# Three moves in a hybrid decoder layer: squares' sums behind scaled chunks, result rows stored from ScalarE's queue, a second buffer for the MLP input

## What was changed

At the start, the raw chunks 12 to 15 of the second half come ahead of the second half's sums, four of these sums are interleaved with the 16 scaled chunks, and the other eleven follow z's first-half eviction; TensorE's ones-product of that sum moves from behind g's tile to behind z's. The first pass's result rows are stored by ScalarE's queue, and SyncE's queue keeps the loads, the hidden values' loads standing at rows 19, 23, 26, 29 of the loads (before: after the loads of rows 14, 19, 24, 29). The second half of the MLP input has a buffer of its own in F's first half, free once h's first half is stored; the two halves' stores are counted apart.

```diff
--- before.py
+++ after.py
@@ -147,7 +147,7 @@
     aa = sb(A0, [128, 32, 264], BF16, "aa")
     pB = sb(A0, [128, 8, 4, 256], BF16, "pB")
     pA = sb(P0, [128, 8, TP], BF16, "pA")
-    u2s = sb(P0, [128, 16, 512], FP16, "u2s")
+    u2s = [sb(P0, [128, 16, 512], FP16, "u2s0"), sb(F0 + 16384, [128, 16, 512], FP16, "u2s1")]
 
     def at_piece(at, name):
         return sb(at, [128, 512], F32, name)
@@ -280,7 +280,7 @@
         rowU_in = [semaphore(f"rowU{i}") for i in range(4)]
         raw_in = {"H": semaphore("rawH_in"), "U": semaphore("rawU_in")}
         st_out = [semaphore(f"st_out{i}") for i in range(4)]
-        u2_kept = semaphore("u2_kept")
+        u2_kept = [semaphore(f"u2_kept{i}") for i in range(2)]
         h_kept = [semaphore(f"h_kept{i}") for i in range(4)]
         f_kept = [semaphore(f"f_kept{i}") for i in range(7)]
         out_kept = semaphore("out_kept")
@@ -421,7 +421,7 @@
                             ones_sum(("NM",), mss, "act", 7, 16)
                     for (kind, t), w in zip(RAW, held):
                         raw_tile(kind, 1, w)
-                        if kind == "g":
+                        if kind == "z":
                             e.wait_ge(dve_done, T.at("dve", "a0", 1, 15))
                             ones_sum(("N1", 0, 1), xacc[1], "act")
                     e.wait_ge(dve_done, T.at("dve", "uTm"))
@@ -668,6 +668,8 @@
                     elif j == 0 and h == 0:
                         e.wait_ge(dve_done, T.at("dve", "u2", 0, 0, 15))
                         e.wait_ge(h_kept[0], 64)
+                    if s == 1 and j == 3 and h == 0:
+                        e.wait_ge(u2_kept[1], 32)
                     e.activation(out=z_half(j, h), in_=bk.rearrange("q (p t) -> q p t", p=2), func=AF.Copy).then_inc(
                         act_done, T.up("act", "z", s, j, h))
                 else:
@@ -852,6 +854,11 @@
                 e.activation(out=banks[6 + o % 2], in_=F[:, h, 2 * quad(n)[3] + oc, :], func=AF.Square).then_inc(
                     act_done, T.up("act", "fq", n, o))
 
+            def send_row(r):
+                h, k = tail_chunk(r)
+                e.wait_ge(dve_done, T.at("dve", "fin", h, k))
+                e.dma_start(out=out_d[k][:, cols(0, h)], in_=rowH[r % 7]).then_inc(f_kept[r % 7], 16)
+
             def into_f(n, name, bk, step):
                 h, oc = GAP[name]
                 kind, s, q, t = quad(n)
@@ -890,11 +897,13 @@
                             root(("NF", 0, h), facc[h], bias=eps[:, 3:4])
                     if n == 96:
                         plain_into_f(0)
+                        send_row(0)
                     continue
                 copy_out(n, "P1", 0, 0)
                 if n == 97:
                     for o in (1, 2, 3):
                         plain_into_f(o)
+                        send_row(o)
                 if 0 < n <= NUP:
                     send(n - 1, 2)
                 if n > 0:
@@ -924,7 +933,13 @@
                     h_root(1, 0)
                 if n == 20:
                     h_root(1, 1)
+                if 96 < n < 104:
+                    send_row(4 * (n - 96))
+                    send_row(4 * (n - 96) + 1)
                 copy_out(n, "P7", 2, 0)
+                if 96 < n < 104:
+                    send_row(4 * (n - 96) + 2)
+                    send_row(4 * (n - 96) + 3)
                 if n < NUP:
                     send(n, 0)
                     relu(n, 2)
@@ -1020,15 +1035,15 @@
             e.wait_ge(dve_done, T.at("dve", "mscale"))
             e.tensor_tensor(out=uTm, in0=msq, in1=gpm.unsqueeze(2).broadcast_to([128, 16, 16]), op=ALU.mult).then_inc(
                 dve_done, T.up("dve", "uTm"))
-            for k in range(1, 8):
-                x_sum(1, k)
             for k in range(12, 16):
                 raw_u(1, k)
-            for k in range(8, 16):
-                x_sum(1, k)
             for k in range(16):
                 scaled(0, k)
+                if k % 4 == 3:
+                    x_sum(1, k // 4 + 1)
             raw_evict("z", 0)
+            for k in range(5, 16):
+                x_sum(1, k)
             e.wait_ge(act_done, T.at("act", "N1", 0, 1))
             raw_evict("v", 1)
             raw_evict("g", 1)
@@ -1394,19 +1409,19 @@
                     glu(4)
                     glu(5)
                 chain(0, c, 2)
-                mlp_input(0, 0, c - 20, u2s[:, c - 20, :])
+                mlp_input(0, 0, c - 20, u2s[0][:, c - 20, :])
             for k in range(14, 16):
-                mlp_input(0, 0, k, u2s[:, k, :])
+                mlp_input(0, 0, k, u2s[0][:, k, :])
             glu(6)
             glu(7)
             e.wait_ge(act_done, T.at("act", "NH", 0, 1))
-            e.wait_ge(u2_kept, 32)
+            e.wait_ge(h_kept[0], 64)
+            e.wait_ge(dve_done, T.at("dve", "u2", 0, 0, 15))
             for k in range(16):
-                mlp_input(0, 1, k, u2s[:, k, :])
+                mlp_input(0, 1, k, u2s[1][:, k, :])
             for j in range(8):
                 if j == 0:
-                    e.wait_ge(dve_done, T.at("dve", "u2", 0, 1, 15))
-                    e.wait_ge(u2_kept, 64)
+                    e.wait_ge(u2_kept[0], 32)
                 pool(j)
             for n in range(16):
                 sum_c(n)
@@ -1622,7 +1637,7 @@
             def keep_u2(h, g):
                 e.wait_ge(dve_done, T.at("dve", "u2", 0, h, 8 * g + 7))
                 e.dma_start(out=u2_d[8 * g:8 * g + 8].rearrange("k p t -> p k t")[:, :, h * 512:(h + 1) * 512],
-                            in_=u2s[:, 8 * g:8 * g + 8, :]).then_inc(u2_kept, 16)
+                            in_=u2s[h][:, 8 * g:8 * g + 8, :]).then_inc(u2_kept[h], 16)
 
             def load_raw(name, src, parts=range(4)):
                 for i in parts:
@@ -1679,7 +1694,8 @@
             shuffle_a(1, 3)
             for i in range(2):
                 shuffle_b(1, i)
-            e.wait_ge(u2_kept, 64)
+            for h in range(2):
+                e.wait_ge(u2_kept[h], 32)
             e.wait_ge(mm_done, T.at("mm", "gb", 1, 15, 1))
             load_raw("H", u2_d)
             e.wait_ge(dve_done, T.at("dve", "m", 1, 1, 15))
@@ -1703,14 +1719,10 @@
             for r in range(7):
                 row_h(r)
             e.wait_ge(mm_done, T.at("mm", "W", 95))
-            for r in range(32):
-                h, k = tail_chunk(r)
-                e.wait_ge(dve_done, T.at("dve", "fin", h, k))
-                e.dma_start(out=out_d[k][:, cols(0, h)], in_=rowH[r % 7]).then_inc(f_kept[r % 7], 16)
-                if r >= 2 and r + 5 < 32:
-                    row_h(r + 5)
-                if r in (9, 14, 19, 24):
-                    load_raw("U", hid_d[1][16:32], [(r - 9) // 5])
+            for r in range(7, 32):
+                row_h(r)
+                if r in (19, 23, 26, 29):
+                    load_raw("U", hid_d[1][16:32], [{19: 2, 23: 3, 26: 0, 29: 1}[r]])
             for n in (112, 120):
                 load_hid(n)
 
```

## The computation

```python
def reference(x, meta, ...):                 # x (8, 2048, 2048), meta (16, 2048) put in front
    u = rms_norm(h, g_pre_mix)
    z_pool, v_conv, g_conv, gate_a, gate_b = split(u @ w_in)      # 1024, 1024, 1024, 2048, 2048
    y_a = causal_multiscale_pool(z_pool, w_pool_grp, pool_scale) @ w_pool_out
    y_b = conformer_conv(v_conv, g_conv, w_dw, ...) @ w_conv_out  # GLU, depthwise 31, LayerNorm, silu
    m = sigmoid(gate_a) * y_a + sigmoid(gate_b) * y_b
    h = h + rms_norm(m @ w_o, g_post_mix)
    u = rms_norm(h, g_pre_mlp)
    f = square(relu(u @ w_up)) @ w_down                           # 2048 -> 8192 -> 2048
    h = h + rms_norm(f, g_post_mlp)
    return h[:, 16:]
```

## Baseline

| | |
|---|---|
| time, three runs | 3049.79 us median (3047.31 to 3406.55) |
| the profiled execution | 3042.74 us, span 3040.9 us (core 6) |
| spans of cores 0 to 7 | 3015.1, 3037.9, 3039.3, 3022.0, 3032.5, 3021.4, 3040.9, 3031.7 us |
| busy | PE 97%, PEld 45%, DVE 48%, ACT 34%, POOL 4% |
| PE waits over 7 us in total | L341 <- weights 21.3, L525 <- DVE f 14.2, L341 <- DVE zx 10.4, L525 <- ACT qp 9.7, L356 <- DVE facc 8.7, L329 <- ACT gsa 7.8 |
| PE busy in 880 to 920 us | core 0 33.17, core 1 24.83, core 2 22.37, core 3 32.73 us |
| PE busy in 2600 to 2700 us | core 0 79.08, core 1 73.30, core 2 76.34, core 3 79.59 us |

### One profiled run, no edit

How to read it: one execution, slowest core, us unless ns; L and a number is a source line. 1 busy time by engine, 2 the same in 40 slices (tenths; PEclk the granted TensorE clock), 3 DMA queues, 4 the chain that set the end, 5 groups by cost and what they waited for, 6 DMA issues and landing times.

```text
span 3040.9 us, 41154 instructions; the slowest of 8 cores (3015.1 to 3040.9 us)
## 1 busy us (share of the span) xinstructions
PE 2935.4 (97%) x14114; PEld 1378.5 (45%) x14244; DVE 1468.2 (48%) x2154; ACT 1021.1 (34%) x1791; POOL 124.5 (4%) x239
## 2 busy tenths in 40 slices
PE   5999999999989999999999999999999999899997
PEld 2445544444445544444444444444444444344446
DVE  5522123735671124434665535333345678555637
ACT  3122253233422350135555555555311123111133
POOL 0000000000000000000000000000000000000000
PEclk9999999999999999999999999999999999789998
DMA  6546757568965646435997686776755674984675
GB/s 169 104 85 108 121 95 176 112 151 182 252 134 102 123 84 137 94 67 127 209 206 149 131 189 126 131 133 131 168 119 112 139 163 87 229 201 86 136 153 166
DMA packets 187162, 424.99 MB, mean 140 GB/s; under 512 B 19408, under 2 KB 113872, under 8 KB 157008
## 3 DMA queue, kind: packets, MB, share of 16 engines
q0 software_dynamic: 33840, 245.91, 47.6%
q1 hardware_dynamic: 112512, 136.07, 14.8%
q10 hardware_dynamic: 40608, 40.39, 4.1%
HBM read 588.47 MB, written 71.30 MB: 217 GB/s over the span
## 4 chain that ended last, share of the span: by engine, by line
PE 83%; DMA 8%; DVE 4%; issue 2%; SPq 1%; ACT 1%; ACTq 0%; DVEq 0%; POOLq 0%
PE pb L525 40%; PE pb L329 34%; PE pb L606 3%; DMA hid_keep<-st 3%; PE pb L534 2%; DMA out<-rowH 2%; PE pb L378 2%; DMA u_keep<-u2s 1%; DVE pt L951 1%; SPq L1596 1%; PE pb L341 1%; DMA f<-x 1%; DMA pB<-pBp 1%; PE pb L388 0%; DMA slot<-w_in 0%
## 5 line engine op out<-in xcount | busy, mean ns | idle before, releaser
L329 PE MATMUL pb<-u,slot 128*128 128x512 bf16 x4311 | 952.8, 380 | 13.3 <-ACT gsa L678 7.8
L329 PEld LDWEIGHTS pb<-u,slot 128*128 128x128 bf16 x4416 | 431.6, 98 | 526.0 <-issue 12.7
L525 PE MATMUL pb<-rawH,wslot 128*128 128x512 f16 x1952 | 452.6, 385 | 9.5 <-ACT qp L822 9.5
L822 ACT ACTIVATE qp<-pb 128x512 f32<-128x512 f32 x342 | 202.7, 593 | 669.3 <-PE pb L525 663.8
L525 PE MATMUL pb<-rawU,wslot 128*128 128x512 f16 x1696 | 389.6, 383 | 0.2 <-ACT qp L822 0.2
L951 DVE TENSOR_TENSOR qp<-qp,pb 128x512 f32<-128x512 f32 x192 | 131.8, 687 | 389.0 <-ACT qp L822 242.1
L525 PEld LDWEIGHTS pb<-rawH,wslot 128*128 128x128 f16 x1952 | 192.9, 99 | 250.8 <-issue 45.5
L525 PEld LDWEIGHTS pb<-rawU,wslot 128*128 128x128 f16 x1696 | 167.1, 99 | 204.7 <-issue 18.5
L832 ACT ACTIVATE qp<-qp 128x512 f32<-128x512 f32 x192 | 120.9, 630 | 208.0 <-DVE qp L951 180.0
L525 PE MATMUL pb<-S4a,wslot 128*128 128x512 f16 x656 | 162.0, 392 | 14.2 <-DVE f L951 14.2
L839 ACT ACTIVATE st<-qp 128x512 f16<-128x512 f32 x256 | 154.4, 622 | 38.6 <-DMA hid_keep<-st 22.1
(11 more groups left out here) (173 smaller groups left out, 2803.0 us busy)
## 6 DMA issues: line engine op xcount, KB each, us to landing
wslot<-w_up POOLq DMA_DIRECT2D x64, 1024.0 KB, 11.2
slot<-w_in POOLq DMA_DIRECT2D x56, 1024.0 KB, 12.4
wslot<-w_dn POOLq DMA_DIRECT2D x56, 1024.0 KB, 10.0
hid_keep<-st ACTq DMA_DIRECT2D x256, 128.0 KB, 7.4
slot<-w_cv POOLq DMA_DIRECT2D x18, 1024.0 KB, 9.9
slot<-w_o POOLq DMA_DIRECT2D x16, 1024.0 KB, 7.9
h_keep<-f SPq DMA_DIRECT2D x16, 1024.0 KB, 18.5
rawH<-hid_keep SPq DMA_DIRECT2D x16, 1024.0 KB, 21.2
```

Of the source, the lines that this page charges most:

```text
L329: inst = e.matmul(bk, lhsT=w[:, k * n + c0:k * n + c0 + 128], rhs=rhs(k), start=(k == 0), stop=(k == nk - 1))
L525: inst = e.matmul(bk, lhsT=wslots[n % 3][:, blk, k, :], rhs=rhs[:, k, :], start=(start and k == 0), stop=(k == 7), skip_group_check=not start)
L822: e.activation(out=qp[at % 6], in_=banks[3 * (n % 2) + src], func=AF.Copy).then_inc(act_done, T.up("act", "r%d" % (i + 1), n))
```

## Measured

Change in run time: -0.34%.

The changed kernel takes 3040.38 us (3032.58 to 3045.88, ten runs) beside 3049.32 us for the kernel before: a ratio of 0.9966, 95% interval 0.9951 to 0.9981. That is 9 us faster, where about 28 were forecast, and the time lies 0.4 us outside the stated range (3002 to 3040).

A forecast was written before the change was run, and what follows sets the result against it. TensorE, busy 97% of the span, was taken to bound the kernel. On core 6, 6 + 10 + 8 = 24 us, a little more for lower clock, gave 3022 us from 3049.8, range 3002 to 3040.

The forecast's parts named there:

- the first tiles: At the start: z's first-half eviction comes about 8.6 us sooner, part is given back, net 6 us.
- the MLP input's own room: At the MLP input: pooling starts about 17 us sooner, removing a 7.8 us stall and about 2 of slow matmuls.
- a lower clock: Whole kernel: a lower clock may go too, winning a little more than the summed 24 us.
- the third term: Row stage: separate queues for row stores and loads win back 8 of some 29 us lost there.
- stores 4 to 6: Row stage: with separate queues these row stores go some 6 us earlier.
- The named way to the other side: Row stage: ScalarE waits for finished rows before bank copies, costing TensorE 3 us in each of seven quads; time 3072 us.
- The other half of that sentence: Row stage: the deferred hidden loads arrive 25 us late for the next quarter.
- the root: At the start: the second half's root must wait for the last sum, at about 81 us, giving part back.

## Review

### Why the prediction was wrong: two terms of three missed, one by its sign

**The sum.** It forecast 3022 us from 3049.8: 6 us from the first tiles, 10 from the MLP input's own room, 8 from storing the finished rows by ScalarE's queue, and some 4 more in case a lower clock went too, which no run isolates. Measured were 3040.4 us against 3049.3, 9 us. The main cause is the third term: moving the row stores, with the hidden loads that moved along, loses 5 to 8 us of mean span instead of winning 8. With the row stores alone put back to the old queue and order (the hidden loads with them), and the rest of the change kept, the mean span of the cores falls from 3022.0 to 3017.4 us on one chip; and that kernel takes 3028.9 us beside 3044.3 before on another, 15 us faster.

**What the row part does.** The prediction held that the bytes stay, but that stores 4 to 6 would go some 6 us earlier and bring the rows forward. They were issued earlier, by 6.4, 5.3 and 4.1 us in the mean of the cores, but landed only 0.9, 2.3 and 2.6 us earlier. Row 7 was finished at 35.3 us from the start of quad 96 instead of 37.5, and this was given back at once: row 11 came at 57.0 us instead of 51.6. The step that failed is the silent assumption that a row's load would still take as long. With stores and loads in separate queues the median load of a row (256 KB) took 12.4 to 17.3 us to land, by core, against 9.5 to 11.5 before; the stores went from 11.0 to 10.2 us in the mean of the cores. These are the medians of issue to landing in the row stage, on core 7 of the kernel with the stores put back, of the changed kernel, and of the changed kernel with the hidden loads at their old places:

```profile
out<-rowH SPq DMA_DIRECT2D x32, 256.0 KB, 11.9
rowH<-h_keep SPq DMA_DIRECT2D x25, 256.0 KB, 11.8
```

```profile
out<-rowH ACTq DMA_DIRECT2D x32, 256.0 KB, 10.3
rowH<-h_keep SPq DMA_DIRECT2D x25, 256.0 KB, 15.9
rawU<-hid_keep SPq DMA_DIRECT2D x4, 1024.0 KB, 22.6
```

```profile
out<-rowH ACTq DMA_DIRECT2D x32, 256.0 KB, 11.4
rowH<-h_keep SPq DMA_DIRECT2D x25, 256.0 KB, 16.7
rawU<-hid_keep SPq DMA_DIRECT2D x4, 1024.0 KB, 19.9
```

On this core a store takes 0.5 to 1.6 us less and a load 4 to 5 us more, with the DMA engines over 90% busy from 40 us after the start of quad 96: the forecast gain is used up. Part of the longer time is that SyncE, free of the stores, issues loads sooner (row 24 at 95.9 us from the start of quad 96 instead of 100.7). The Trainium skill, in "DMA: Bandwidth & Descriptors", section "Queues, rings and completion order", has each DMA engine take turns between the queues that have work for it. By that rule a queue of stores takes turns from the loads, and these medians agree with it. The slower loads alone explain why nothing was won, not the loss: with the stores on ScalarE's queue and the hidden loads at their old places, the mean span was only 0.4 to 0.8 us above that with the stores put back.

**The places of the hidden loads.** The change also moved four 1 MB loads of the next quarter's hidden values from behind row loads 14, 19, 24, 29 to behind 19, 23, 26, 29, and the prediction gave that no term of its own in the sum. With only these places restored, the mean span was 3018.2 us against the change's 3022.0 on the same chip, so by mean span they carry most of the loss. Row 23 comes at nearly the same time in all kernels (107 to 111 us), and rows 24 to 31, with three of the four large loads among them, take 41 to 44 us in the changed kernel, 37 with the old places and 34 to 35 with one queue and the old places. The load of row 24, the first behind the second large load, took 27.6 us in the mean of the cores, against 9.3 before, 14.3 with the old places and 10.9 with the late places but one queue; there the mean span was 3.0 us above that with the old places, on different chips. So this row's load suffers behind the large one only when the stores have a queue of their own; the first load behind the first large one (row 20) differs less, 15 to 17 us with one queue and 15 to 22 with two. What stays open is how large the part of the places is when both meet: 3.8 us of mean span on one chip, 7.6 across two, and in the length of the stage 3.0 to 4.1 us, where the second queue alone costs about as much (2.9 to 4.4 us).

**The named way to the other side.** It was that ScalarE, in order, would be held by finished rows ahead of its bank copies and hold TensorE. The waits are there, 18 to 66 us of them by core, but with one queue they cost next to nothing: with ScalarE waiting at the same places and sending nothing, it stood 48.8 us behind rows on one core, and the mean span was 3017.6 us against 3016.9 without. The likely reason, argued and not measured, is that the rows are late first and TensorE would have stood for them a product later. With two queues, sending the rows behind the bank copies instead of ahead of them gave a mean span of 3023.0 us against 3022.0 and 3024.9 of the change. The other half of that sentence, late hidden loads, had the right object and the wrong victim: in the changed kernel's two profiles TensorE waited for them on one core (3.1 us) and on two (8.1 us each), in the kernel before on two (7.2 us each); it was the last rows that came later, on most cores.

**First tiles.** The mechanism was right: z's second half began 8.9 us sooner on the same core. Of the forecast 6 us, 3.8 are left where the next tile begins (88.3 us instead of 92.1), and this part alone has a mean span of 3027.1 us beside 3030.3, 3.2 us with a standard error of 1.0. The mis-sized term is what was given back. The prediction counted the root, but not that the meta tokens' small products and their evictions on ScalarE stand behind it, a table load and four sigmoids: 1.65 and 2.62 us of TensorE's time. Whether these 3.2 us pass the gates is open: in the one profile of this part alone they were gone when the up projection began (1373.4 us, 1372.1 before).

**MLP input.** Forecast 10 us, with more on cores 1 and 2. With the stores put back the two other parts win 13.3 us of mean span, of which the first tiles are 3.2, so this part is worth about 10; it is taken by difference and was not run alone. On core 1 TensorE's wait at the gates fell from 15.2 to 4.5 us. The forecast had it gone. It is not, as the trace shows it, because z's fourth buffer overlaps the new room, and the copies into it wait 20.42 us for a store that SyncE issues 13 us after its data is ready; the size of the whole term came out right with that step missed.

### What to carry to other kernels

With the DMA engines over 90% busy, a second queue won nothing here, and what the ring of buffers waits for (the loads) took longer to land. Before splitting a stream over two queues, ask which transfers then come out behind. In a stage of small urgent transfers, look at where the large ones for a later stage stand: here, crowded among the last, they held up the rows that end the stage. A change of their order deserves a term of its own in the forecast. A long wait on an engine is no proof of its cost: put the same wait alone into the good kernel and measure.

### What the runs showed of the hardware

A second queue changed how long transfers take, not how many bytes move. From 20 to 140 us after the start of quad 96, mean of eight cores, the DMA engines moved 206 GB/s in the kernel before, 205 and 202 with the stores put back, 206 in both profiles with ScalarE's queue and the hidden loads at their old places, 200 with one queue and the late places, and 194 and 196 in the changed kernel. The low rate goes with the late places; whether it is a cause or only another face of the longer stage, no run tells.

A core can show a granted clock between its two levels (1.2 and 2.4 GHz) for long. In the kernel before, cores 6 and 7 had 0.81 of full speed through most of 2600 to 2761 us, and eight matmuls took 2.27 us on core 6 instead of 1.89; the other six cores showed none of it, nor did any core of the changed kernel's profiles. On the last chip 43 of 120 cores' spans of the kernel before had a mean clock under 0.983 and averaged 3050.9 us, against 3031.2 for the others. What brings it about, no run here shows.
